# Loading the input projection's weights in eight interleaved parts

## The diff under test

Tile k now holds the rows 128k to 128k + 127: partition 8m + i holds row 128k + 16i + m. A block is loaded by eight transfers, the i-th of which fills the partitions i, i + 8, i + 16, ...; the sixteen partitions of one transfer hold sixteen successive rows. The two gate loads are cut in the same way. The scaled x goes into new tiles with its columns permuted to match, so the transposes read successive columns. g_mix is loaded as 8 rows, permuted on VectorE and turned on TensorE.

```diff
+STRIDE = 8
...
+        xn = [over("v_c", 0, "xn_0", [P, D]), over("v_c", 4096, "xn_1", [P, D]), over("k_t", 0, "xn_2", [P, D]), over("k_t", 4096, "xn_3", [P, D]),
+              over("v_tok", 0, "xn_s", [P, D])]
...
-        w_in = d["w_in"].rearrange("(p k) n -> p k n", p=P)
+        w_in = d["w_in"].rearrange("(k i m) n -> m i k n", k=KD, i=STRIDE)
...
+        def loads_of(n):
+            return STRIDE if BLOCKS[n][0] in IN_COL or BLOCKS[n][0] == "gates" else 1
+
         def landed(eng, n):
-            eng.wait_ge(w_landed[SLOT[n]], 16 * (SLOT_TURN[n] + 1))
+            eng.wait_ge(w_landed[SLOT[n]], 16 * sum(loads_of(m) for m in range(n + 1) if SLOT[m] == SLOT[n]))
...
-            sp.dma_start(gmix[:], d["g_mix"].rearrange("(p k) -> p k", p=P)).then_inc(gmix_in, 16)
+            sp.dma_start(gmix_rows[:], d["g_mix"].rearrange("(k p) -> k p", p=P)).then_inc(gmix_in, 16)
...
-                    return w_in[:, k0:k0 + kt, o:o + tiles * P]
+                    return w_in[:, :, k0:k0 + kt, o:o + tiles * P]
...
-                    sp.dma_start(gate_tile()[:, 0], w_in[:, :, COL_AF:COL_AF + P]).then_inc(w_landed[SLOT[n]], 16)
-                    sp.dma_start(gate_tile()[:, 1], w_in[:, :, COL_AF + GATE_STEP:COL_AF + GATE_STEP + P]).then_inc(gate_m_in, 16)
+                    for i in range(STRIDE):
+                        sp.dma_start(gate_tile()[i:P:STRIDE, 0], w_in[:, i, :, COL_AF:COL_AF + P]).then_inc(w_landed[SLOT[n]], 16)
+                    for i in range(STRIDE):
+                        sp.dma_start(gate_tile()[i:P:STRIDE, 1], w_in[:, i, :, COL_AF + GATE_STEP:COL_AF + GATE_STEP + P]).then_inc(gate_m_in, 16)
+                elif kind in IN_COL:
+                    for i in range(STRIDE):
+                        sp.dma_start(ring_tile(n, kt, tiles)[i:P:STRIDE], source(n)[:, i]).then_inc(w_landed[SLOT[n]], 16)
                 else:
                     sp.dma_start(ring_tile(n, kt, tiles), source(n)).then_inc(w_landed[SLOT[n]], 16)
...
-                        last = pe.transpose(psum[:, 7, k * NEW:(k + 1) * NEW], xs[0:NEW, b, k:D:KD], ident[0:NEW, 0:NEW])
-                    last.then_inc(smp_done, 1)
+                        last = pe.transpose(psum[:, 7, k * NEW:(k + 1) * NEW], xn[b][0:NEW, k * P:(k + 1) * P], ident[0:NEW, 0:NEW])
+                    pe.wait_ge(gmix_turned, 1)
+                    pe.transpose(psum[:, 7, KD * NEW:KD * NEW + KD], gmix_perm[:], ident[0:KD, 0:KD]).then_inc(smp_done, 1)
...
-                    last = pe.transpose(psum[:, x_bank(k), b * P:(b + 1) * P], xs[:, b, k:D:KD], ident)
+                    last = pe.transpose(psum[:, x_bank(k), b * P:(b + 1) * P], xn[b][:, k * P:(k + 1) * P], ident)
...
-                dve.tensor_scalar(xs[0:rows, b, :], xs[0:rows, b, :], inv[0:rows, b:b + 1], None, ALU.mult).then_inc(xn_ready, 1)
-            dve.wait_ge(gmix_in, 16)
+                dve.tensor_scalar(xn[b][0:rows].rearrange("p (k m i) -> p k m i", k=KD, i=STRIDE), xs[0:rows, b, :].rearrange("p (k i m) -> p k m i", k=KD, i=STRIDE),
+                                  inv[0:rows, b:b + 1], None, ALU.mult).then_inc(xn_ready, 1)
+                if n == 0:
+                    dve.wait_ge(gmix_in, 16)
+                    dve.tensor_copy(gmix_perm[:].rearrange("k (m i) -> k m i", i=STRIDE), gmix_rows[:].rearrange("k (i m) -> k m i", i=STRIDE)).then_inc(gmix_turned, 1)
             dve.wait_ge(smp_done, 1)
+            dve.tensor_copy(gmix[:], psum[:, 7, KD * NEW:KD * NEW + KD]).then_inc(gmix_ready, 1)
```

More of the change, by code:

```diff
@@ L487, in build @@
         sc = keep("sc", [P, 2, T])
+        gmix_rows, gmix_perm = over("sc", 1536, "gmix_rows", [KD, P]), over("sc", 2048, "gmix_perm", [KD, P])
         rows1, rows2, rows3 = (over("sc", 512 * n, f"rows{n + 1}", [P, P]) for n in range(3))
@@ L576, in build @@
             sem(n) for n in ("wshi_ready", "ws_ready", "cols_done", "cols_ready", "gates_done", "gates_out", "gln_ready", "lsg_ready", "cum_ready", "ws_spread", "gate_m_in", "hid_done"))
+        gmix_ready, gmix_turned = sem("gmix_ready"), sem("gmix_turned")
         lpad_ready, past_turned, past_out, lf_done, lf_ready = (
@@ L903, in rounded @@
                 act.activation(high_part(t), source_part(t), ACT.Copy).then_inc(hi_ready, 1)
-            act.wait_ge(gmix_in, 16)
+            act.wait_ge(gmix_ready, 1)
             for k in range(KD):
@@ L994, in gate_weights @@
                 landed(act, GATE_BLOCK)
-                act.wait_ge(gate_m_in, 16)
+                act.wait_ge(gate_m_in, 16 * STRIDE)
                 act.wait_ge(zeroed, 2)
@@ L1163, in _ @@
             for b in range(QB):
-                last = pe.transpose(psum[:, x_bank(KD - 1), b * P:(b + 1) * P], xs[:, b, KD - 1:D:KD], ident)
+                last = pe.transpose(psum[:, x_bank(KD - 1), b * P:(b + 1) * P], xn[b][:, (KD - 1) * P:D], ident)
             last.then_inc(xt_done, 1)
@@ L1527, in _ @@
                 link(dve.reciprocal(inv[0:rows, b:b + 1], dev[0:rows, b:b + 1]))
-                dve.tensor_scalar(xs[0:rows, b, :], xs[0:rows, b, :], inv[0:rows, b:b + 1], None, ALU.mult).then_inc(xn_ready, 1)
-            dve.wait_ge(gmix_in, 16)
+                dve.tensor_scalar(xn[b][0:rows].rearrange("p (k m i) -> p k m i", k=KD, i=STRIDE), xs[0:rows, b, :].rearrange("p (k i m) -> p k m i", k=KD, i=STRIDE),
[3 more added lines that the diff above has]
+                    dve.tensor_copy(gmix_perm[:].rearrange("k (m i) -> k m i", i=STRIDE), gmix_rows[:].rearrange("k (i m) -> k m i", i=STRIDE)).then_inc(gmix_turned, 1)
             dve.wait_ge(smp_done, 1)
+            dve.tensor_copy(gmix[:], psum[:, 7, KD * NEW:KD * NEW + KD]).then_inc(gmix_ready, 1)
+            dve.wait_ge(gmix_ready, 1)
             dve.tensor_tensor(smp[:], heads(psum[:, 7, 0:KD * NEW], NEW), gmix[:].unsqueeze(2).broadcast_to([P, KD, NEW]), ALU.mult).then_inc(smp_ready, 1)
```

## The program it belongs to

```python
h = _rmsnorm(x, g_mix)        # x * rsqrt(mean(x*x) + eps) * g_mix, D_MODEL = 1024
z = h @ w_in + b_in           # w_in: 1024 x 8208
(aq, ak, av, af, mq, mk, mv, mi, mf, mo, cb, cc, cx, ga, gm, gc) = _split_cols(z)
```

## Baseline

| | before |
|---|---|
| time, median of 3 runs | 524.17 us (519.11 to 534.39) |
| the profiled execution: time, span | 517.48 us, 515.7 us |
| TensorE matmul, busy | 438.3 us (85%) |
| VectorE, busy | 229.4 us (44%) |
| ScalarE, busy | 197.3 us (38%) |
| GpSimd, busy | 137.9 us (27%) |
| HBM read | 91.00 MB |
| chain that ended last | PE 55%, DMA 19%, DVE 11%, SyncE's queue 6% |

### One profiled run, no edit

How to read it: one execution, slowest core, us unless ns; L and a number is a source line. 1 busy time by engine, 2 the same in 40 slices (tenths; PEclk the granted TensorE clock), 3 DMA queues, 4 the chain that set the end, 5 groups by cost and what they waited for, 6 DMA issues and landing times.

```text
span 515.7 us, 9142 instructions; the slowest of 8 cores (489.7 to 515.7 us)
## 1 busy us (share of the span) xinstructions
PE 438.3 (85%) x3646; PEld 405.0 (79%) x3646; DVE 229.4 (44%) x529; ACT 197.3 (38%) x423; POOL 137.9 (27%) x126
## 2 busy tenths in 40 slices
PE   3496805499799999979599899999999999899994
PEld 2396805499798766569499798599998999899994
DVE  2644104056715463144832433065389999500033
ACT  5624004283537553234544440232663333202222
POOL 8338004023403061006303463000244445000000
PEclk9787965699889999979789977979999999999996
DMA  8879876785974532896546872359999999988701
GB/s 220 186 119 106 153 225 144 185 166 75 144 151 124 102 87 38 106 175 196 165 109 152 215 257 58 115 165 268 306 304 306 310 299 317 332 275 271 244 3 24
DMA packets 49294, 92.76 MB, mean 180 GB/s; under 512 B 2646, under 2 KB 8019, under 8 KB 49248
## 3 DMA queue, kind: packets, MB, share of 16 engines
q1 hardware_dynamic: 47460, 89.23, 68.2%
q0 software_dynamic: 1648, 2.89, 2.1%
q10 hardware_dynamic: 144, 0.07, 0.1%
HBM read 91.00 MB, written 1.17 MB: 179 GB/s over the span
## 4 chain that ended last, share of the span: by engine, by line
PE 55%; DMA 19%; DVE 11%; SPq 6%; issue 5%; ACT 2%; POOLq 0%; POOL 0%; DVEq 0%; ACTq 0%
DMA ring<-in_w_in 19%; PE psum L1242 19%; PE psum L1217 8%; PE psum L1193 4%; PE psum L1194 4%; PE psum L1185 4%; PE psum L1207 3%; DVE t_f L1764 3%; SPq L744 2%; DVE ring_b L1543 2%; SPq L746 2%; SPq L743 1%; PE psum L1433 1%; PE psum L1420 1%; DVE y_f L1757 1%
## 5 line engine op out<-in xcount | busy, mean ns | idle before, releaser
L796 POOL TENSOR_TENSOR ring_b<-ring,w_hi 128x1024 bf16<-128x1024 f32 x23 | 57.8, 2520 | 206.5 <-ACT w_hi L903 206.5
L903 ACT ACTIVATE w_hi<-ring 128x1024 fp32r<-128x1024 f32 x64 | 65.9, 1054 | 65.9 <-DMA ring<-in_w_in 57.7
L1193 PE MATMUL psum<-a_hi,w_hi 128*128 128x260 f32 x256 | 67.3, 299 | 6.0 <-ACT w_hi L903 3.5
L1194 PE MATMUL psum<-a_lo,w_hi 128*128 128x260 f32 x256 | 66.1, 295 | 0.0
L1217 PE MATMUL psum<-h_two,w_hi 128*128 128x208 f32 (+1 forms) x256 | 41.2, 305 | 20.2 <-ACT k_t L930 11.0
L1193 PEld LDWEIGHTS psum<-a_hi,w_hi 128*128 128x128 f32 x256 | 51.7, 202 | 6.5 <-ACT w_hi L903 6.5
L1242 PE MATMUL psum<-a_own,ring 128*128 128x112 f32 x480 | 55.9, 276 | 0.5 <-DVE gate_p L1830 0.5
L1242 PEld LDWEIGHTS psum<-a_own,ring 128*128 128x128 f32 x480 | 54.5, 192 | 0.9 <-DVE gate_p L1830 0.9
L1217 PEld LDWEIGHTS psum<-h_two,w_hi 128*128 128x128 f32 x256 | 35.8, 213 | 23.4 <-ACT k_t L930 11.8
L1194 PEld LDWEIGHTS psum<-a_lo,w_hi 128*128 128x128 f32 x256 | 51.6, 202 | 0.0
L1543 DVE TENSOR_TENSOR ring_b<-ring,w_hi 128x1024 bf16<-128x1024 f32 x25 | 35.4, 1418 | 26.4 <-ACT w_hi L903 26.4
(11 more groups left out here) (375 smaller groups left out, 783.9 us busy)
## 6 DMA issues: line engine op xcount, KB each, us to landing
ring<-in_w_in SPq DMA_DIRECT2D x32, 1024.0 KB, 14.7
ring<-in_w_up SPq DMA_DIRECT2D x22, 1024.0 KB, 9.0
ring<-in_w_down SPq DMA_DIRECT2D x10, 1024.0 KB, 7.1
ring<-in_w_o SPq DMA_DIRECT2D x4, 1024.0 KB, 6.1
ring<-in_w_ple_gate SPq DMA_DIRECT2D x4, 1024.0 KB, 5.1
xs<-in_xp SPq DMA_DIRECT2D x4, 512.0 KB, 8.2
ring<-in_w_oc SPq DMA_DIRECT2D x2, 1024.0 KB, 6.5
ring<-in_w_oa SPq DMA_DIRECT2D x2, 1024.0 KB, 8.0
```

Source lines behind the costliest of these rows:

```text
L796: pool.tensor_tensor(low_part(t), source_part(t), high_part(t).bitcast(F32), ALU.subtract).then_inc(lo_pool, 1)
L903: act.activation(high_part(t), source_part(t), ACT.Copy).then_inc(hi_ready, 1)
L1193: pe.matmul(dst, high[:, k - k0, j * P:(j + 1) * P], a_hi[:, k, cols_], start=(k == 0), stop=False)
L1194: last = pe.matmul(dst, high[:, k - k0, j * P:(j + 1) * P], a_lo[:, k, cols_], start=False, stop=False)
```

## Expected

The prediction took the arrival of w_in to bound most of the first 225 us. From 524.2 us it took 26.4 for faster loads and added 1.0 at the start: 498.8, predicted as 499 us, between 468 and 528.

## On the chip

Change in run time: +4.6%.

| | before | after |
|---|---|---|
| time, median of 4 runs each | 521.64 us (515.88 to 534.39) | 541.31 us (536.29 to 550.21) |
| ratio, after to before | | 1.046, 95% interval 1.0276 to 1.0645 |
| the profiled execution: time, span of its slowest core | 517.48 us, 515.7 us | 539.87 us, 538.1 us |
| TensorE matmul, busy | 438.3 us | 441.1 us |
| HBM read | 91.00 MB | 91.00 MB |

The account below looks back on a forecast made before the run.

Parts of the forecast that it names:

- input-projection weights are slow to arrive: First 225 us: the kernel is mostly bound by the arrival of w_in; TensorE has little to do in the waits.
- the three waits of together 86.0 us: Stretches of waiting for w_in in the chain of waits: 45.97, 17.83 and 22.15 us, expected to shrink to about 59.6.
- the 26.4 us that the forecast took off: Saving on the waits for w_in, 86.0 us to about 59.6, if w_in loads at w_up's rate.
- w_in would come to the rate of w_up: Loads of w_in: from 185 GB/s at DMA share 0.86 to w_up's 304 at 0.98, saving 26.4 us.
- the way to the other side: Loads of w_in: slowness lies in the pieces, not their order; the rate stays, about 536 us; chance of slower 0.14.
- Its condition: For the slower outcome: slowness of w_in lies in the pieces themselves, not their order, so that the rate stays.
- its price for an issue, 0.55 us: Cut loads of w_in: eight issues at some 0.55 us each take 4.4 us for each block.
- three waits of 3.9 us: Slower outcome: eight issues for each block put about 3.9 us on each of the three waits for w_in.
- the cut's price goes by blocks alone: Slower outcome: issues priced at 4.4 us for each block of w_in, about 3.9 us on each wait.
- 1 us at the start: Start of the kernel: scaling x into permuted columns and turning g_mix add about 1 us.

## Looking back

### Why the prediction was wrong

It forecast 499 us, in a range of 468 to 528; the kernel took 541.31. The main cause of the measured outcome is that every load is cut into eight transfers: with the cut alone, in the old row order, the kernel took 540.35 us against 515.2 to 519.5 of before, and with neighbouring rows in whole loads 520.6 to 526.4.

- **That input-projection weights are slow to arrive, and that TensorE waits for them: right in part.** After the change too the loss lies ahead of the w_o and w_up matmuls: they start at 366.24 us instead of 344.06, and the rest takes as long as before. But the three waits of together 86.0 us, which the forecast let shrink, run from a load's issue to its landing, and TensorE was not idle in them: in the trace of before it is busy for 26.28, 9.86 and 20.89 us of them, so it was idle there for 28.9 us in all, hardly more than the 26.4 us that the forecast took off.
- **That w_in would come to the rate of w_up with neighbouring rows, and save 26.4 us: wrong, and this is the step that failed.** The trace of before showed 215 GB/s for each unit of busy time of the DMA engines while w_in was loaded, and 310 for w_up; it did not show why. The forecast took the row order for the reason. No run shows which rows the engines read at one time in either order, nor the saving of 26.4 us. With whole loads of neighbouring rows the rate was 225 (on the mean of the eight cores 249 against 248), a load landed in 13.6 us (14.7 before), and the time was 1.0117 of before (0.9988 to 1.0246). Nor was each byte of the blocks slower there. Each piece that a DMA engine moves has a record in the trace (49,294 on the slowest core of before): on the slowest core of before, from 50 to 75 us, a 2 KB piece of w_in took 106 ns on average, and one from 400 to 425 us, when w_up streams, 105. The 512 B pieces of the gate loads, at 272 ns each, filled the engines for 0.29 of that stretch and the 2 KB pieces for 0.24; the rest of the busy time went to other loads. Later, from 110 to 350 us, a 2 KB piece took 130 ns on the mean of the eight cores. Why was not found: where in memory the pieces start (a row of w_in is 8208 x 4 = 32,832 B long) was not varied, nor was the reading of the same weights by eight cores at once.
- **That cutting the loads was a side matter: wrong.** The sum had no term for it; it stood as the way to the other side, at 536 us with a chance of 0.14. Its condition held, since the rate did not change with the order, and its price for an issue, 0.55 us, was near: 0.596 was measured. But it let the price fall on three waits of 3.9 us, so that its 536 us came near is in part luck. In fact SyncE falls behind from the start: it has the first blocks and the gate loads out at 60 us instead of 32, and the next two blocks at 81 instead of 51. From 30 to 70 us the cores take in 114 GB/s instead of 160 (mean of eight), and from 70 to 110 us TensorE is busy for 14.5 of 40 us instead of 23.3.
- **That the cut's price goes by blocks alone: not so.** The sixteen small gate transfers, 64 KB each in pieces of 512 B, cost most for their number: cut alone they hold SyncE for 48 us, where the two whole gate loads of before held it for 18.7, and the time rises by some 5 us (two executions). In the trace of before a 512 B piece took an engine 119 ns from 30 to 70 us and a 2 KB piece 116 (mean of eight cores), so these loads are dear for their bytes even whole. For cut blocks, eight issues at 0.596 us are 4.8 us for 1 MB: by this estimate the stream stays below some 220 GB/s even if nothing else delays it.
- **The partitions of a transfer: no part of it was seen.** Eight transfers over 64 partitions each took 541.27 us, eight over sixteen 540.35, a single execution each; two halves of 64 partitions took 1.0126 of before (0.9998 to 1.0253). With halves the slowest core moved 188 GB/s from 50 to 75 us against 185 before, and the mean of the eight cores was 189 against 200; as the two halves of a block were mostly under way at once, whether a half is slow by itself was not shown.
- **1 us at the start: too little.** VectorE scales its first 128 rows 4.0 us later, since the permutation of g_mix stands in front and waits for its load, and the first product with the weights starts 2.8 us later (22.33 against 19.54 us). In whole loads this and the neighbouring rows together leave a ratio of 1.0117 whose interval includes 1.

By the size of a transfer: with eight of 128 KB in place of one of 1 MB the kernel took 540 us, with two of 512 KB 524 to 527, with one 515 to 520.

Open: why SyncE is held so long at cut gate loads, and for less than 5 us at the two whole ones that begin equally late (but then for longer at the cut blocks behind), was not shown. That both the cut gate loads and the cut blocks delay what is issued behind them is shown. The DMA records say how much is queued: at the end of an issue of the first four blocks that held SyncE for over 1.2 us, the pieces issued and not yet begun were 3,678 KB before and 768 KB after, and for the gate loads 2,372 and 309 KB (mean of eight cores). In transfers that is 5.1 and 6.4, and 3.5 and 4.7. So SyncE was held at a similar number of transfers, and cut ones put far fewer bytes ahead of the engines; what sets the point at which it is held was not shown, since no run varied it by itself. How the loss after 110 us comes about was also not followed load by load: 192 cut transfers there have a ratio of 1.0194, but its interval includes 1.

### What to carry to other kernels

Before a load is cut to reorder its reads, try the order with whole loads: here one run showed no gain from the order (1.0117 of before, 0.9988 to 1.0246). A queue that runs ahead of the engines was worth more here than a transfer that lands sooner: the median landing fell from 14.7 to 5.8 us, for an eighth of the bytes, while SyncE had the same blocks out 30 us later (81 against 51 us) and the kernel lost 22 us. A low rate at a high DMA share (121 GB/s at 0.95, where w_up had 312 at 0.99) says that the engines are held, not by what; before a rate is put down to one tensor, look which sizes of pieces fill the engines in that stretch.

### What the runs showed of the hardware that was not expected

- An issue of a 128 KB transfer on SyncE took 0.58 to 0.60 us (median), more than one of 1 MB in 128 partitions (0.381). Halves of 64 partitions took at least 0.595.
- The busy share of the DMA engines rose to 0.95 while they moved 121 GB/s (50 to 75 us of after's slowest core, when the cut gate loads were under way), against 0.99 for 312 GB/s with w_up. The share does not tell how much more could be moved.
- A 512 B piece of the gate loads took a DMA engine as long as a 2 KB piece of the blocks beside it (119 and 116 ns, before, 30 to 70 us, mean of eight cores).
- Sixteen partitions eight apart and 64 partitions two apart made no difference in time (540.35 and 541.27 us, a single execution each).
